# Key projection with three column tiles per tile of x, and attention in array tiles, in an encoder on eight cores

**Profiler page.** How to read it: one execution, slowest core, us unless ns; L and a number is a source line. 1 busy time by engine, 2 the same in 40 slices (tenths; PEclk the granted TensorE clock), 3 DMA queues, 4 the chain that set the end, 5 groups by cost and what they waited for, 6 DMA issues and landing times.

```text
span 456.9 us, 7880 instructions; the slowest of 8 cores (454.3 to 456.9 us)
## 1 busy us (share of the span) xinstructions
PE 444.1 (97%) x3134; PEld 367.5 (80%) x3134; DVE 318.9 (70%) x549; ACT 273.1 (60%) x423; POOL 2.1 (0%) x11
## 2 busy tenths in 40 slices
PE   8899999999989999999999999999999999999994
PEld 8899888888868977767678676899995778889883
DVE  2858566044562896876869762689986889988982
ACT  3941250223357667766567560759876898878962
POOL 1000000000000000000000000000000000000000
PEclk9899999999999999999999999999999999999999
DMA  7999994052200866787269999867424999999941
GB/s 184 329 279 318 304 332 151 1 184 93 93 0 1 276 243 232 279 273 265 94 226 294 346 300 357 290 261 245 137 83 153 300 337 339 339 346 342 345 169 46
DMA packets 20068, 104.96 MB, mean 230 GB/s; under 512 B 2496, under 2 KB 5440, under 8 KB 8896
## 3 DMA queue, kind: packets, MB, share of 16 engines
q1 hardware_dynamic: 19888, 104.45, 68.4%
q10 hardware_dynamic: 144, 0.00, 0.0%
HBM read 103.93 MB, written 0.52 MB: 229 GB/s over the span
## 4 chain that ended last, share of the span: by engine, by line
PE 92%; DVE 2%; DMA 2%; ACT 1%; issue 1%; SPq 0%; ACTq 0%; DVEq 0%
PE ps L682 14%; PE ps L686 13%; PE ps L683 13%; PE ps L531 8%; PE ps L827 8%; PE ps L710 7%; PE ps L484 7%; PE ps L647 4%; DMA wring<-in_w_mix 2%; PE ps L856 2%; PE ps L628 2%; PE ps L547 2%; PE ps L927 2%; PE ps L561 1%; PE ps L695 1%
## 5 line engine op out<-in xcount | busy, mean ns | idle before, releaser
L1427 DVE TENSOR_TENSOR w_lo<-wring,w_hi 128x1024 fp32r<-128x1024 f32 (+1 forms) x144 | 162.7, 1162 | 33.4 <-ACT w_hi L1043 31.1
L1043 ACT ACTIVATE w_hi<-wring 128x1024 fp32r<-128x1024 f32 (+1 forms) x144 | 142.1, 1016 | 54.2 <-PE ps L686 51.5
L682 PE MATMUL ps<-w_hi,h_hi 128*128 128x512 f32 (+1 forms) x188 | 71.7, 381 | 0.0
L686 PE MATMUL ps<-w_hi,h_lo 128*128 128x512 f32 (+1 forms) x188 | 69.9, 372 | 0.0
L683 PE MATMUL ps<-w_lo,h_hi 128*128 128x512 f32 (+1 forms) x188 | 69.8, 371 | 0.0
L682 PEld LDWEIGHTS ps<-w_hi,h_hi 128*128 128x128 f32 x188 | 35.4, 188 | 8.5 <-issue 2.5
L686 PEld LDWEIGHTS ps<-w_hi,h_lo 128*128 128x128 f32 x188 | 35.4, 188 | 6.3
L683 PEld LDWEIGHTS ps<-w_lo,h_hi 128*128 128x128 f32 x188 | 35.4, 189 | 5.7
L682 PE MATMUL ps<-w_hi,a_hi 128*128 128x512 f32 x88 | 35.6, 405 | 0.0
L686 PE MATMUL ps<-w_hi,a_lo 128*128 128x512 f32 x88 | 34.7, 395 | 0.0
L683 PE MATMUL ps<-w_lo,a_hi 128*128 128x512 f32 x88 | 34.7, 394 | 0.0
(11 more groups left out here) (242 smaller groups left out, 711.0 us busy)
## 6 DMA issues: line engine op xcount, KB each, us to landing
wring<-in_w_up SPq DMA_DIRECT2D x40, 1024.0 KB, 8.2
wring<-in_w_dn SPq DMA_DIRECT2D x22, 1024.0 KB, 12.1
wring<-in_w_mix SPq DMA_DIRECT2D x13, 1024.0 KB, 15.7
wring<-in_w_conv SPq DMA_DIRECT2D x8, 1024.0 KB, 9.8
wring<-in_w_up_last SPq DMA_DIRECT2D x8, 512.0 KB, 8.3
wring<-in_w_proj SPq DMA_DIRECT2D x4, 1024.0 KB, 4.8
x_raw<-in_x_band SPq DMA_DIRECT2D x8, 352.0 KB, 9.5
bias<-in_near SPq DMA_DIRECT2D x1, 1024.0 KB, 17.3
```

The costliest lines, as they stand in the source:

```text
L682: pe.matmul(into, x_hi, w_hi[:, buf, cols], start=start, stop=False)
L686: return pe.matmul(into, x_lo, w_hi[:, buf, cols], start=False, stop=stop)
L1043: se.activation(w_hi[:, buf, 0:words], unit_in(j), ACT.Copy).then_inc(hi_ready, 1)
L1427: ve.tensor_tensor(w_lo[:, buf, 0:words], unit_in(j), w_hi[:, buf, 0:words].bitcast(F32), ALU.subtract).then_inc(lo_ready, 1)
```

**Timings so far.**

| quantity | value |
| --- | --- |
| time, median of 3 runs | 459.23 us (458.09 to 459.48) |
| the profiled execution's own time | 458.72 us |
| span of its slowest core | 456.9 us (cores: 454.3 to 456.9) |
| PE busy | 444.1 us, 97% |
| weight loads (PEld) busy | 367.5 us, 80% |
| DVE busy | 318.9 us, 70% |
| ACT busy | 273.1 us, 60% |
| chain that ended last | PE 92%, DVE 2%, DMA 2%, ACT 1% |
| TensorE busy, 0 to 10 and 10 to 20 us | 8.31 and 8.48 us, granted clock 1.00 and 0.83 |

**Task.**

```python
h = _rmsnorm(x, g_mix[0])
u_a, v_a, q_b, k_b, v_b = jnp.split(h @ w_in[0], 5, axis=-1)     # 512 columns each
# mixer A: 8 groups, blocks of 128 positions
u = gelu(u_a); v = layernorm(gelu(v_a), a_ln_g, a_ln_b)
gate = einsum('hij,bnjhd->bnihd', w_s * mask, v) + b_s           # w_s: (8, 128, 128)
y_a = u * gate
# mixer B: 8 heads of 64; each 64-frame chunk attends to itself and the 8 chunks before
s = einsum('bnqhd,bnkhd->bhnqk', q, k_band) * 64 ** -0.5         # 576 keys per chunk
p = softmax(where(valid, s + rel_bias, -1e30))
y_b = einsum('bhnqk,bnkhd->bnqhd', p, v_band)
x = x + concatenate([y_a, y_b]) @ w_out[0]
```

**Change tried.**

- The key weights are laid out by rows of w_in, not by column tiles. For each tile of x, TensorE multiplies column tiles 0, 1 and 2, each of the three passes over all three tiles; the norm's sums stand before the last tile of x; column tile 3 comes behind. The loads of the first weights, their splits and the releases of their buffers follow this order, the copies of the first positions (x_first) move ahead of the norm's root, and the warm-up products are 22 instead of 30.
- Scores: the heads go in pairs. Each head's product has its own 64 rows of queries and keys as operands (before, all 128 rows, with zeros in the other head's). They wait for both heads before, and stand ahead of the transposes of the even unit.
- Halo values and gate products are made in two halves of 64 output partitions, only with what is needed in each; the gate products of two tiles are made together, behind units 4 and 6, and VectorE takes each such pair, and each halo product, in one instruction.
- On VectorE, bias and maximum of unit s + 2 come ahead of the normalisation of unit s + 1.

The diff, with unchanged lines left out:

```diff
@@ -66,7 +66,7 @@
 STACK_BUFS = 4
-WARM_UP = 30
+WARM_UP = 22
 WARM_NORM = 8
@@ -204,7 +204,7 @@
             sem(n) for n in ("second_loaded", "first_hi_ready", "first_lo_ready", "second_hi_ready", "second_lo_ready"))
-        first_copied = sem("first_copied")
+        first_copied, key_unit = sem("first_copied"), sem("key_unit")
         first_loaded, consts_set, q_cleared = sem("first_loaded"), sem("consts_set"), sem("q_cleared")
@@ -254,9 +254,9 @@
-            return j + 1 if j == 0 else j
-        loads = [(w_mix[0], wa_lo_ready, 1, second_lo_ready, 1)]
+            return j
+        loads = [(w_mix[0], second_lo_ready, 1, wa_lo_ready, 1)]
         loads += [(w_mix[n], wa_lo_ready, count_a(2 * n + 1)) for n in range(1, 6)]
@@ -264,7 +264,9 @@
-            return ((k_done, j + 1), (va_unit, j - 3), (v_unit, j - 7))[j // 4]
+            if j < 3:
+                return key_unit, j + 1
+            return ((k_done, MT), (va_unit, j - 3), (v_unit, j - 7))[j // 4]
@@ -335,6 +337,9 @@
             return (u, None) if u < 2 else (None, u - 2)
+        GATES_AT = (4, 6)
+        FILLS = MT + len(GATES_AT)
@@ -389,13 +394,15 @@
             first = loads[0][0]
-            sp.dma_start(wring[:, 0, 0:D // 2], first[:, 0:D // 2]).then_inc(first_loaded, 16)
+            sp.dma_start(wring[:, 0, 0:MIX], first[:, 0:MIX]).then_inc(first_loaded, 16)
             for k in range(NT):
                 sp.dma_start(x_raw[:, k, :], x_band[k]).then_inc(x_loaded[k], 16)
-                if k == 1:
-                    sp.dma_start(wring[:, 0, D:PAIR], first[:, D:PAIR]).then_inc(second_loaded, 16)
-                    sp.dma_start(wring[:, 0, D // 2:D], first[:, D // 2:D]).then_inc(w_loaded[0], 16)
-            load(1)
+                if k == 0:
+                    sp.dma_start(wring[:, 0, MIX:D], first[:, MIX:D]).then_inc(second_loaded, 16)
+                elif k == 1:
+                    sp.dma_start(wring[:, 0, D:PAIR], first[:, D:PAIR]).then_inc(w_loaded[0], 16)
+                elif k == 3:
+                    load(1)
             for i in range(2, 4):
@@ -464,33 +471,30 @@
-            def keys(m, k):
-                hi, lo = (wa_hi_ready, count_a(m)), (wa_lo_ready, count_a(m))
-                if m == 0 and k < NT // 2:
-                    hi, lo = (first_hi_ready, 1), (first_lo_ready, 1)
-                elif m == 1:
-                    hi, lo = (second_hi_ready, 1), (second_lo_ready, 1)
+            def keys(k, tiles):
+                if tiles[0] == 0:
+                    hi, lo = (wa_hi_ready, count_a(k // 2)), (wa_lo_ready, count_a(k // 2))
+                    if k < 2:
+                        hi, lo = ((first_hi_ready, 1), (second_hi_ready, 1))[k], ((first_lo_ready, 1), (second_lo_ready, 1))[k]
+                    pe.wait_ge(*hi)
+                    pe.wait_ge(x_hi_ready, k + 1)
                 for n, (w, x) in enumerate(((wa_hi, x_hi), (wa_lo, x_hi), (wa_hi, x_lo))):
-                    if n == 0:
-                        pe.wait_ge(*hi)
-                    elif n == 1:
+                    if tiles[0] == 0 and n == 1:
                         pe.wait_ge(*lo)
-                    if n == 0 and m == 0:
-                        pe.wait_ge(x_hi_ready, k + 1)
-                    if n == 2 and m == 0:
+                    elif tiles[0] == 0 and n == 2:
                         pe.wait_ge(x_lo_ready, k + 1)
-                    for half in range(2):
-                        last = pe.matmul(ps[:, 2 * m + half, 0:HALF], w[:, m % UNIT_BUFS_A, k * P:(k + 1) * P],
-                                         x[:, k, half * HALF:(half + 1) * HALF], start=(k == 0 and n == 0), stop=(k == NT - 1 and n == 2))
-                if k == NT - 1:
-                    last.then_inc(k_done, 1)
-            for m, k in ((0, 0), (0, 1), (1, 0), (1, 1)):
-                keys(m, k)
-            for k in range(2, NT):
-                keys(0, k)
-                keys(1, k)
+                    for m in tiles:
+                        at = (k % 2) * MIX + m * P
+                        for half in range(2):
+                            last = pe.matmul(ps[:, 2 * m + half, 0:HALF], w[:, k // 2, at:at + P],
+                                             x[:, k, half * HALF:(half + 1) * HALF], start=(k == 0 and n == 0), stop=(k == NT - 1 and n == 2))
+                        if k == NT - 1 and n == 2:
+                            last.then_inc(k_done, 1)
+                return last
+            for k in range(NT - 1):
+                keys(k, range(MT - 1))
@@ -503,11 +507,12 @@
             last.then_inc(stats_done, 1)
-            for m in range(2, MT):
-                if m == 3:
-                    pe.wait_ge(root_ready, 2)
-                for k in range(NT):
-                    keys(m, k)
+            keys(NT - 1, range(MT - 1))
+            pe.wait_ge(root_ready, 2)
+            for k in range(NT):
+                last = keys(k, (MT - 1,))
+                if k % 2 and k < NT - 1:
+                    last.then_inc(key_unit, 1)
@@ -556,11 +561,13 @@
                 else:
-                    pe.wait_ge(biased, u - 1)
-                if head is not None:
-                    pe.matmul(ps[:, at, :], q_own[:, head, :], kt[:, head // 2, MAIN0:MAIN0 + BANK], start=True, stop=True)
-                    pe.matmul(ps[:, at + 1, 0:KEYS - BANK], q_own[:, head, :], kt[:, head // 2, MAIN0 + BANK:BAND],
-                              start=True, stop=True).then_inc(scores_done, 1)
+                    pe.wait_ge(biased, u)
+                    for hh in range(2):
+                        pe.matmul(ps[:, 2 * hh, :], q_own[rows(hh), head + hh, :], kt[rows(hh), head // 2, MAIN0:MAIN0 + BANK], start=True, stop=True)
+                    for hh in range(2):
+                        pe.matmul(ps[:, 2 * hh + 1, 0:KEYS - BANK], q_own[rows(hh), head + hh, :], kt[rows(hh), head // 2, MAIN0 + BANK:BAND],
+                                  start=True, stop=True).then_inc(scores_done, 1)
                     return
@@ -604,39 +611,37 @@
                     for n in range(5):
-                        into = ps[:, 6, pair * HD:(pair + 1) * HD]
-                        if n < 4:
-                            last = pe.matmul(into, v_tok[:, 1 + n, m * P:(m + 1) * P],
-                                             probs_t[:, u % 4, n * P + pair * HD:n * P + (pair + 1) * HD], start=(n == 0), stop=False)
-                        else:
-                            last = pe.matmul(into, v_tok[:, 0, m * P:(m + 1) * P],
-                                             probs_t[:, u % 4, n * P + pair * HD:n * P + (pair + 1) * HD], start=False, stop=True)
+                        for hh in range(2):
+                            at, query = m * P + hh * HD, n * P + pair * HD + hh * HALO
+                            last = pe.matmul(ps[rows(hh), 6, pair * HALO:(pair + 1) * HALO], v_tok[:, (1 + n) % 5, at:at + HD],
+                                             probs_t[:, u % 4, query:query + HALO], start=(n == 0), stop=(n == 4))
                 last.then_inc(pv_done, 1)
...
-                if s >= 2 * MT:
+                if s >= MT:
                     return
-                m = s % MT
                 if s:
...
                     pe.wait_ge(v_taken, 2)
-                if s < MT:
-                    w = weights(U_LOAD + m // 2)
-                    for k in range(NT):
-                        last = pe.matmul(ps[:, 7, 0:QUERIES], w[:, (m % 2) * D + k * P:(m % 2) * D + (k + 1) * P], xg[:, k, :],
-                                         start=(k == 0), stop=(k == NT - 1))
-                    last.then_inc(fill_done, 1)
-                    return
-                if m == 0:
-                    pe.wait_ge(ln_step, 11)
-                    pe.wait_ge(ws_masked, 1)
-                for hh in range(2):
-                    at = hh * QUERIES
-                    pe.matmul(ps[:, 7, at:at + HALO], va_tok[:, 0, m * P:(m + 1) * P], ws[:, 2 * m + hh, P - HALO:P], start=True, stop=True)
-                    last = pe.matmul(ps[:, 7, at + HALO:at + QUERIES], va_tok[:, 1, m * P:(m + 1) * P], ws[:, 2 * m + hh, :],
-                                     start=True, stop=True)
+                w = weights(U_LOAD + s // 2)
+                for k in range(NT):
+                    last = pe.matmul(ps[:, 7, 0:QUERIES], w[:, (s % 2) * D + k * P:(s % 2) * D + (k + 1) * P], xg[:, k, :],
+                                     start=(k == 0), stop=(k == NT - 1))
+                last.then_inc(fill_done, 1)
+            def gates(i):
+                pe.wait_ge(fill_taken, MT + i)
+                pe.wait_ge(ln_step, 11)
+                pe.wait_ge(ws_masked, 1)
+                for m in (2 * i, 2 * i + 1):
+                    at = (m % 2) * QUERIES
+                    for n, (c0, c1) in enumerate(((0, HALO), (HALO, QUERIES))):
+                        for hh in range(2):
```

(77 more changed lines are left out.)

**Estimate beforehand.** The prediction took TensorE to bound both changed stretches, so work leaving its queue leaves the time. It took 3.7 us off at the start and 6 us in attention, giving 449.5 us, range 445 to 455.

**Outcome.** Faster: a run takes 1.5% less time than it did.

The kernel with the change took 452.94 us against 459.23 us, a ratio of 0.9853 with a 95% interval of 0.9831 to 0.9874: 1.5% faster. Its profiled execution took 452.94 us with a span of 451.1 us. Two more executions took 451.26 and 451.93 us, with slowest cores of 449.5 and 450.1 us, so the profile shows the longest of these three.

What follows compares the result with a forecast made beforehand.

Steps and rivals of the forecast that it cites:

- Attention: Attention stretch: row halves 4.4 us, gates 1.8 and halo values up to 1, limited by VectorE's pace; 6 us taken.
- The row halves of the array: Scores in attention: two heads in the two row halves take one head's 1.13 us together, saving 4.4 us.
- The gates: Gate products in attention: 0.9 us for each of four tiles halves, saving 1.8 us.
- The halo values: Halo value products in attention: a gain of up to 1 us.
- The order of scores and bias: Attention: VectorE's 7.9 us idle before the bias shrinks as scores come ahead of the transposes; no price of its own.
- The pace of VectorE: Last heads of attention: VectorE sets the pace, a pair of heads taking about 4.8 us instead of 6 to 7.
- The start: Key products at the start: weight waits, slow clock and an earlier first product give 4.4 us; 3.7 taken.
- The shift behind attention: Everything behind attention: the gain goes through to the end, since TensorE bounds the rest too.
- The strongest other way: Row halves not at once, score blocks open TensorE every pair, fewer warm-up products leave clock low: 461 us; slower had 0.04.

**Why the direction and the range were right, and 449.5 us was not.**

**The main cause.** Attention became 6.0 us shorter, from 39.4 to 33.4 us on every core. With the new attention alone, keys as before, it was the same 33.4 us, and the cores' median span fell from 455.4 to 449.1 us; with the new keys alone it fell to 453.6. The whole change took 452.94 us against 459.23.

**Attention, right in its sum.** The prediction took 6 us, and 6.0 was measured. Its parts were weighed otherwise, so that the sum fits is in part luck. The row halves of the array, priced at 4.4 us, do run at once: two heads' scores take 1.28 us where one took 1.13. With each head's scores put back on all 128 rows a pair took 2.27 us and attention was 36.7 us long, so the row halves are worth 3.3 us. The Trainium skill says the same in "TensorE: Matmul & The Clock Gate", Part 3 on packing small matmuls: products at distinct places of the array run concurrently; the trace agrees (1.28 us against 2.27). The gates went from 4 x 0.90 to 2 x 0.77 us, 2.1 us less where 1.8 was forecast. The halo values were to gain up to 1 us and gained 1.9: the first of two units took 2.28 us in the kernel before (109.09 to 111.37), and takes 1.23 with the change (106.22 to 107.45), as the timelines of TensorE show, before first:

```profile
109.09 1.10 PE L609 MATMUL ps<-probs_t,v_tok 128*128 128x64 f32 x8
...
111.37 1.08 PE L561 MATMUL ps<-kt,q_own 128*128 128x512 f32 x2
```
```profile
106.22 1.31 PE L616 MATMUL ps<-probs_t,v_tok 128*64 128x32 f32 x40
107.45 2.44 PE L630 MATMUL ps<-xg,wring 128*128 128x160 f32 x16
```

The order of scores and bias got a sentence and no price of its own, but it is worth 2.3 us: with the scores put back behind the transposes, the bias behind the normalisation and the new tiles kept, attention took 35.7 us; TensorE had the same 31.0 us of work and stood 4.8 us idle against 2.5, its transposes waiting up to 2.15 us for VectorE. The terms do not add: scores, gates and halo values take 4.0 + 2.1 + 1.9 = 8.0 us off TensorE, and the stretch fell by 6.0, as TensorE then waits for VectorE.

**The pace of VectorE, a little short.** In the last heads VectorE was to set the pace, with 4.8 us for a pair of heads. The pair that also has gates takes 5.3: from 114.22 to 119.51 us in this timeline of the kernel with the change. The pair ahead of it took 4.4 (109.82 to 114.22).

```profile
114.22 1.13 PE L567 MATMUL ps<-kt,q_own 64*128 64x512 f32 x4 [0.37 <-DVE small L1368]
...
119.51 1.13 PE L567 MATMUL ps<-kt,q_own 64*128 64x512 f32 x4 [0.64 <-DVE small L1368]
```

The next scores now wait 0.37 and 0.64 us for VectorE, whose bias instruction stands behind its reads of the value products and the gates. TensorE no longer bounds this stretch alone.

**The start, mis-sized for the typical core.** The start of the kernel, up to the first gMLP value product, was to give 3.7 us: 0.87 and 0.66 us of waits for weights, 1.7 us of slow clock and up to 1.2 us by an earlier first product. These came from the trace of the slowest core, which alone of the eight had the fall of the clock between 10 and 20 us and whose key products ended at 46.9 us. The other seven ended them at 44.3 to 45.8. With the change all end at 43.3 to 44.7: the slowest core gained 3.1 us, the median core 1.2. Part of the 3.1 is luck: with the new keys alone one core of eight had the fall again and ended its key products at 45.7 us. Of the median core's 1.2 us the earlier first product is 0.8 (9.4 us instead of 10.2, at the median). It now waits for x where the warm-up products end too soon, 0.47 us on one core and 2.09 on another.

**The shift behind attention, the step that failed.** The prediction let the whole gain of the start and of attention go through to the end, because TensorE bounds the rest too. It did go through the feed-forward, 159.6 us in both. In the tap products of the convolution the slowest core then lost 3.9 us (26.2 to 30.1 us), and the median core 0.8. TensorE stopped for up to 1.92 us with the cause "issue", which means that the profile shows nothing that it waited for, in the middle of a group of products, and on the slowest core the granted clock then averaged 0.72 over 6 us. A 16 KB load of code came late there, by its size, its number (25 for 6488 records) and its place one of TensorE's own. The change had moved the place in the code where it is needed from behind the last group of taps into its middle. In eight profiles with 25 such stops TensorE stops after 5307 to 5309 matmuls and weight loads every time, and goes on 2.2 to 2.7 us after the start of the load. With 11 wide warm-up products in place of 22 narrow ones, 44 fewer records ahead, the taps went from 26.6 to 27.9 us back to 26.2 to 26.8. The Trainium skill writes in "Runtime: NRT & Kernel Launch", Instruction fetch mechanics, that code is refilled in 16 KiB blocks and that the cost of crossing a boundary is mostly hidden. The size agrees with the trace. Hidden it is on seven of eight cores in the kernel before, where one core stopped for 0.43 us, but not here, with up to 1.92 us on five of eight. With taps of 26.2 us on every core the slowest would have ended at 448.3 us (449.8 less 1.5), by estimate a time of 450.1 (with the 1.8 us that lie between the slowest span and the time), near the forecast of 449.5.

**The strongest other way**, for 461 us, was that the row halves don't run at once, that the block of scores leaves TensorE idle in every pair, and that fewer warm-up products leave the clock low. The first did not happen. The second did in part, with 0.37 and 0.64 us in two of four pairs. Of the third there is no sign in the profiled execution with the change: the clock was full from 8 to 28 us on all cores. With the new keys alone one core had 0.83 in 10 to 20 us, but so had one with 30 warm-up products, before.

**Open.** What delays the code load on some cores is not known. Not tried was what the gates and halo values give by themselves, which engine's order counts more, and what the fewer warm-up products give without the new key order.

**What to carry to other kernels.**

Price a change on a typical core as well as on the slowest: a dip of the clock that one core in eight has is no gain for the others. When TensorE bounds a stretch of softmax units, fewer products and an order that keeps the next scores and bias ahead of the normalisation are each worth something, and the one uncovers the need for the other. Look behind the changed code too, where small products follow each other densely: idle time with the cause issue there can come from a code load that a changed number of instructions has moved. Here 48 records more ahead of the taps brought it in, and 44 fewer took most of it away.

**What the runs showed of the hardware.**

- In the taps TensorE issues a 128x128 product about every 0.03 us (64 in 1.9 us), and there a load of its code that starts 18 to 19 us after the first tap instead of 17 leaves it idle for 0.6 to 1.9 us. The same place in the code stopped it again in a second execution of the kernel with the change, on six of eight cores. In 25 stops of eight profiles it ran dry after 5307 to 5309 matmuls and weight loads, and went on 2.2 to 2.7 us after the load's start.
- Two products of 64 rows by 512 columns in float32, in the two row halves, take 0.97 us to the next products (100.90 to 101.87), against 1.83 us (121.95 to 123.78) when both use all rows.
- A fall of the granted clock followed single stops of TensorE of about 2 us: 1.92 us in the taps on one core, 2.15 us in attention, with the order of the kernel before and the new tiles, on four of eight cores. The other four had the same 2.15 us and kept the clock, and so did the cores with stops of 0.3 to 1.7 us in the taps.
